# A layer norm cut into finer steps, its sums of squares taken later, and its scale and shift spread out, in an eight-core diffusion backbone

### What does this kernel compute?

```python
def layer_norm(x, g, b):
    xf = x.astype(jnp.float32)
    mu = jnp.mean(xf, axis=-1, keepdims=True)
    var = jnp.mean(jnp.square(xf - mu), axis=-1, keepdims=True)
    return ((xf - mu) * lax.rsqrt(var + LN_EPS) * g + b).astype(x.dtype)

for l in range(DEPTH):                                   # DEPTH = 4
    sh1, sc1, g1, sh2, sc2, g2 = ada_mod(cond, w_ada[l], b_ada[l])
    h = x * (1 + sc1) + sh1
    if l % 2 == 0:
        ...                                              # scan and gated MLP, then w_out_ab
    else:
        mix = fourier_mixer(h) @ w_out_c[j]
    x = layer_norm(DEEPNORM_ALPHA * x + g1 * mix, ln_g[l, 0], ln_b[l, 0])
    h = x * (1 + sc2) + sh2
    f = jnp.square(jax.nn.relu(h @ ffn_w1[l])) @ ffn_w2[l]
    x = layer_norm(DEEPNORM_ALPHA * x + g2 * f, ln_g[l, 1], ln_b[l, 1])
```

### What was edited?

The norm of a block becomes twelve steps that each yield: the remaining sums, the statistics, an empty step, the transposes, and eight single VectorE passes; the `HB` write of a pair of chunks comes one step after its second pass. Squares go to six chunks of `HB` instead of two, and their sums are taken three groups behind; the sums that are left at a block's end are taken in the first step of its norm, so after the next block's first group. `drive` counts only steps that ran. The scale and shift of `XS` are done one at a time by `trickle`: in the second half of w2, between the groups of w1, and in the odd mixer. An odd mixer starts before the last block's norm is done and drives it between its first matmuls; in the last layer blocks are stored as soon as they are finished.

```diff
@@ -420,13 +420,17 @@
         TT(B2T[:, slot], scp, bt, ALU.mult, [bMOD[l], bLN], [bG2[slot]])
         TT(B2T[:, slot], B2T[:, slot], sh, ALU.add, [bMOD[l], bG2[slot]], [bG2[slot]])
 
+    def trickle(n):
+        for _ in range(min(n, len(deferred))):
+            x_, g_, b_, buf_ = deferred.pop(0)
+            TS(x_, x_, g_, b_, ALU.mult, ALU.add, [buf_, bLN], [buf_])
+
     def flush_deferred():
-        for (x_, g_, b_, buf_) in deferred:
-            TS(x_, x_, g_, b_, ALU.mult, ALU.add, [buf_, bLN], [buf_])
-        del deferred[:]
+        trickle(len(deferred))
 
     stat = {}
     pend = []
+    NZ = 6
 
     def v2(ap):
         return ap.rearrange("p (a n) -> p a n", a=2)
@@ -438,11 +442,11 @@
             add(acc, v2(XS[:, 0, blk(b)]), v2(XS[:, 1, blk(b)]), ALU.add, [bXS[0][b], bXS[1][b]], bacc)
         elif dc > 1:
             add(acc, acc, v2(XS[:, dc, blk(b)]), ALU.add, bacc + [bXS[dc][b]], bacc)
-        zi = 4 + dc % 2
+        zi = 2 + dc % NZ
         ACT(HB[:, zi, blk(b)], XS[:, dc, blk(b)], AF.Square, [bXS[dc][b]], [bHB[zi][b]])
         pend.append((b, dc))
 
-    def ln_drain(keep=0):
+    def ln_sums(keep=0):
         while len(pend) > keep:
             b, dc = pend.pop(0)
             if dc == 0:
@@ -450,14 +454,16 @@
                 hold.add(banks.index(bk))
                 stat[b] = (bk, bb)
             bk, bb = stat[b]
-            zi = 4 + dc % 2
+            zi = 2 + dc % NZ
             for i in range(4):
                 c0 = b * 512 + i * 128
                 MMS(bk[:, i:i + 1], HB[:, zi, c0:c0 + 128], ONESB[:, 0:1], dc == 0 and i == 0, dc == KC - 1,
                     [bHB[zi][b], bONES], [bb])
 
     def ln_parts(li, b, g2slot):
-        ln_drain()
+        while any(p[0] == b for p in pend):
+            ln_sums(len(pend) - 1)
+        yield
         bk, bb = stat.pop(b)
         acc = HB[:, 0:2, blk(b)].bitcast(F32)
         bacc = [bHB[0][b], bHB[1][b]]
@@ -482,30 +489,41 @@
                 TR(tk[:, i * 128:(i + 1) * 128], s[:, c0 + i:c0 + i + 1].broadcast_to([128, 128]), IDENT[:], [bs, bIDENT], [tb])
         yield
         m = mcol(b)
-        for k0 in range(0, KC, 2):
-            xg = XS[:, k0:k0 + 2, blk(b)]
-            bx = [bXS[k0][b], bXS[k0 + 1][b]]
-            TT(xg, xg, rk[:].unsqueeze(1).broadcast_to([128, 2, 512]), ALU.mult, bx + [rb], bx)
-            TT(xg, xg, mk[:].unsqueeze(1).broadcast_to([128, 2, 512]), ALU.subtract, bx + [mb], bx)
+
+        def write_h(k0):
             for kc in (k0, k0 + 1):
                 x = XS[:, kc, blk(b)]
                 if li != 7:
                     ACT(HB[:, kc, blk(b)], x, AF.Identity, [bXS[kc][b], bG2[g2slot]], [bHB[kc][b]],
                         scale=G2T[:, g2slot, kc, m:m + 1], bias=B2T[:, g2slot, kc, m:m + 1])
                 deferred.append((x, LNG[:, li * 8 + kc:li * 8 + kc + 1], LNB[:, li * 8 + kc:li * 8 + kc + 1], bXS[kc][b]))
-            yield
-        hold.discard(banks.index(rk))
-        hold.discard(banks.index(mk))
+
+        for k0 in range(0, KC, 2):
+            xg = XS[:, k0:k0 + 2, blk(b)]
+            bx = [bXS[k0][b], bXS[k0 + 1][b]]
+            TT(xg, xg, rk[:].unsqueeze(1).broadcast_to([128, 2, 512]), ALU.mult, bx + [rb], bx)
+            yield
+            TT(xg, xg, mk[:].unsqueeze(1).broadcast_to([128, 2, 512]), ALU.subtract, bx + [mb], bx)
+            if k0 == KC - 2:
+                hold.discard(banks.index(rk))
+                hold.discard(banks.index(mk))
+            yield
+            write_h(k0)
 
     def drive(gens, n=1):
-        for _ in range(n):
-            if gens:
-                try:
-                    next(gens[0])
-                except StopIteration:
-                    gens.pop(0)
+        while n and gens:
+            try:
+                next(gens[0])
+                n -= 1
+            except StopIteration:
+                gens.pop(0)
 
     background = []
+
+    def drain_background():
+        while background:
+            drive(background)
+
 
     def zstep(bk, bb, l, which_g, dc, b):
         STT(XS[:, dc, blk(b)], bk[:], modsc(l, which_g, dc, mcol(b)), XS[:, dc, blk(b)], ALU.mult, ALU.add,
@@ -543,18 +561,12 @@
                        [bs_, bIN[kc][b]], [bb])
                 zstep(bk, bb, l, 2, dc, b)
                 ln_push(b, dc, PTT)
-                ln_drain(keep=1)
-                drive(background)
-
-        proj(0)
-        ln_drain()
-        background.append(ln_parts(li, 0, g2slot))
-        proj(1)
-        ln_drain()
-        background.append(ln_parts(li, 1, g2slot))
-        proj(2)
-        ln_drain()
-        background.append(ln_parts(li, 2, g2slot))
+                ln_sums(keep=3)
+                drive(background, 1 if dc < 4 else 2)
+
+        for b in range(NB):
+            proj(b)
+            background.append(ln_parts(li, b, g2slot))
 
     def run_interleaved(gens):
         gens = list(gens)
@@ -852,7 +864,6 @@
         DMA("sp", PD1, pd1[0], [], [bPD1])
         DMA("sp", PD1b, pd1[1], [], [bSlot[2], bSlot[3]])
         DMA("sp", PD2, pd2[:, :, :, :], [], [bPD2])
-        flush_deferred()
 
         def step1(t, ys):
             b = t // 4
@@ -867,6 +878,9 @@
 
         for t in range(8):
             step1(t, t)
+            drive(background, 2)
+            trickle(1)
+        drain_background()
         for tb in range(2):
             PDt = PD1 if tb == 0 else PD1b
             bPDt = [bPD1] if tb == 0 else [bSlot[2], bSlot[3]]
@@ -883,6 +897,8 @@
                         ACOPY(FB[:, 2 * g + kk, blk(tb)], bk[:], [bb], [bFB[2 * g + kk][tb]])
                     else:
                         VCOPY(FB[:, 2 * g + kk, blk(tb)], bk[:], [bb], [bFB[2 * g + kk][tb]])
+                    trickle(1)
+        flush_deferred()
         mark("  fnetU2_%d" % l)
         for t in range(8, 12):
             step1(t, t - 8)
@@ -926,6 +942,8 @@
                     STT(HID[:, fc, blk(b)], bk[:], 0.0, HID[:, fc, blk(b)], ALU.is_gt, ALU.mult, [bb, bHID[fc][b]], [bHID[fc][b]])
                     bb.r.pop("act", None)
                     drive(background)
+                    if fq > 1:
+                        trickle(1)
 
         def w1_load(fq):
             if fq < len(w1pre.get(l, ())):
@@ -945,8 +963,6 @@
         next(agen, None)
         for fq in range(2, 8):
             slv, bs_ = w1_load(fq)
-            if fq == 3:
-                flush_deferred()
             w1_groups(slv, bs_, fq, range(NB))
             next(agen, None)
         mark("  w2_%d" % l)
@@ -981,17 +997,16 @@
         for b in range(NB):
             for i, dc in enumerate(range(4, 8)):
                 w2_group(res[i][0], res[i][1], dc, b)
-                drive(background, 2)
-            ln_drain()
+                drive(background, (3, 5, 5, 0)[i])
+                if b and i > 1:
+                    trickle(4)
+                    if lastl and i == 3:
+                        out_block(b - 1)
             background.append(ln_parts(li2, b, 1))
-        if lastl:
-            flush_deferred()
-            out_block(0)
-            out_block(1)
         if l + 1 < DEPTH and (l + 1) % 2 == 0:
             even_pre(l + 1, (l + 1) // 2)
-        while background:
-            drive(background)
+        if lastl or (l + 1) % 2 == 0:
+            drain_background()
         if lastl:
             out_block(2)
```

### What did one profiled run look like?

How to read it: one execution, slowest core, us unless ns; L and a number is a source line. 1 busy time by engine, 2 the same in 40 slices (tenths; PEclk the granted TensorE clock), 3 DMA queues, 4 the chain that set the end, 5 groups by cost and what they waited for, 6 DMA issues and landing times.

```text
span 2500.9 us, 27169 instructions; the slowest of 8 cores (2484.1 to 2500.9 us)
## 1 busy us (share of the span) xinstructions
PE 2068.1 (83%) x11225; PEld 975.4 (39%) x11432; DVE 1140.5 (46%) x1685; ACT 771.7 (31%) x1167; POOL 177.0 (7%) x222
## 2 busy tenths in 40 slices
PE   1457879999879879999855687899998897999985
PEld 0123334444434434444421243444443343444442
DVE  0577555322371455322368856353225336442135
ACT  1575343310131343310138734332003124332000
POOL 0000310000000210000000013000000012000000
PEclk9678999999989999999977899999998899999997
DMA  9551116555040116445030211355513011222202
GB/s 205 93 101 20 34 34 104 99 102 102 1 122 14 21 34 111 96 98 102 17 59 0 36 34 34 68 102 102 101 34 88 35 34 34 51 51 51 51 1 102
DMA packets 25139, 161.16 MB, mean 64 GB/s; under 512 B 2868, under 2 KB 3252, under 8 KB 7864
## 3 DMA queue, kind: packets, MB, share of 16 engines
q0 software_dynamic: 19008, 135.54, 29.8%
q1 hardware_dynamic: 6008, 23.88, 2.7%
HBM read 288.60 MB, written 6.34 MB: 118 GB/s over the span
## 4 chain that ended last, share of the span: by engine, by line
PE 65%; DVE 16%; issue 9%; ACT 5%; DMA 4%; POOL 0%; another core or an unknown queue 0%; SPq 0%; DVEq 0%; ACTq 0%; POOLq 0%
PE pb L313 62%; DVE XS L331 6%; DVE BIG L346 2%; ACT HB L322 2%; DVE XS L346 2%; DMA XS<-xin 2%; ACT BIG L322 2%; DVE XS L337 2%; DVE BIG L331 1%; PE pb L316 1%; DVE BIG L710 1%; PE pb L319 1%; DMA RING<-ffn_w 1%; DMA RING<-w_ada 1%; ACT pb L322 0%
## 5 line engine op out<-in xcount | busy, mean ns | idle before, releaser
L313 PE MATMUL pb<-HB,RING 128*128 128x512 bf16 x3563 | 822.9, 390 | 55.1 <-ACT HB L322 12.9
L313 PE MATMUL pb<-BIG,RING 128*128 128x512 bf16 x3742 | 860.4, 384 | 6.5 <-issue 1.1
L313 PEld LDWEIGHTS pb<-HB,RING 128*128 128x128 bf16 x3648 | 362.1, 100 | 498.6 <-issue 59.5
L313 PEld LDWEIGHTS pb<-BIG,RING 128*128 128x128 bf16 x3840 | 369.1, 99 | 425.8 <-issue 22.3
L346 DVE SCALAR_TENSOR_TENSOR BIG<-pb,BIG 128x512 bf16<-128x512 f32 x384 | 262.1, 691 | 401.6 <-ACT BIG L322 377.8
L346 DVE SCALAR_TENSOR_TENSOR XS<-pb,MOD,XS 128x512 f32<-128x512 f32 x192 | 143.8, 750 | 605.8 <-PE pb L313 593.4
L322 ACT ACTIVATE BIG<-pb 128x512 bf16<-128x512 f32 (+1 forms) x432 | 255.9, 596 | 510.9 <-PE pb L313 465.5
L322 ACT ACTIVATE HB<-XS 128x512 bf16<-128x512 f32 x192 | 120.0, 627 | 719.2 <-DVE XS L346 680.2
L331 DVE TENSOR_TENSOR XS<-XS,pb 128x1024 f32<-128x1024 f32 x192 | 231.3, 1217 | 7.1 <-PE pb L319 3.5
L313 PE MATMUL pb<-BIG 128*128 128x512 bf16 (+2 forms) x584 | 131.2, 375 | 116.9 <-ACT BIG L325 107.1
L322 ACT ACTIVATE HB<-XS,B2T,G2T 128x512 bf16<-128x512 f32 x168 | 127.5, 806 | 146.3 <-DVE XS L331 146.3
(11 more groups left out here) (75 smaller groups left out, 968.0 us busy)
## 6 DMA issues: line engine op xcount, KB each, us to landing
RING<-ffn_w POOLq DMA_DIRECT2D x64, 1024.0 KB, 8.4
RING<-w_ada POOLq DMA_DIRECT2D x48, 1024.0 KB, 12.4
RING<-w_in_ab POOLq DMA_DIRECT2D x8, 1024.0 KB, 9.8
XS<-xin SPq DMA_DIRECT2D x8, 768.0 KB, 44.6
yout<-XS SPq DMA_DIRECT2D x12, 512.0 KB, 3.5
RING<-w_out_ab POOLq DMA_DIRECT2D x4, 1024.0 KB, 8.3
RING<-w_out_c POOLq DMA_DIRECT2D x4, 1024.0 KB, 8.5
BIG<-pd SPq DMA_DIRECT2D x2, 2048.0 KB, 10.0
```

Source lines behind the costliest of these rows:

```text
L313: P.add("pe", lambda e: e.matmul(out, lhsT=lhsT, rhs=rhs, start=start, stop=stop), reads, writes)
```

### How long did it take before?

| what | value |
|---|---|
| time, median of 3 | 2502.11 us (2499.97 to 2547.17) |
| profiled execution, its time | 2502.57 us |
| its span, slowest core | 2500.9 us (cores 2484.1 to 2500.9) |
| TensorE matmul busy | 2068.1 us, 83% |
| VectorE busy | 1140.5 us, 46% |
| ScalarE busy | 771.7 us, 31% |
| GpSimd busy | 177.0 us, 7% |
| share of the chain that ended last | PE 65%, DVE 16%, issue 9%, ACT 5%, DMA 4% |
| mean granted TensorE clock, core 4 | 0.930 |

### Faster or slower?

Faster: a run takes 5.5% less time than it did.

The changed kernel takes 2368.22 us (median); against the kernel before the ratio is 0.945, 95% interval 0.939 to 0.952. The profiled execution took 2368.04 us, with a span of 2366.5 us on its slowest core.

A forecast was written before the change was run, and what follows sets the result against it. TensorE was taken to bound the kernel, waiting around the norms on vector and scalar work. Gains of 52 + 20 + 24 + 7 + 8 = 111 us, less some 10 us, gave 2402 us, between 2375 and 2445.

The forecast's parts named there:

- the sums of squares: Out-projections and w2: TensorE's 94.6 us wait for ScalarE's squares; later sums take the square out of its way.
- the layer boundaries: Odd entries, layer 2's entry and the kernel's end: norm and scale-and-shift work moved; 24, 7 and 8 us gained.
- Out-projections: 52 us forecast: Four out-projections: about 55 us each where 68 stood, VectorE's 15.5 us a block remaining; 4 x 13 = 52 us gained.
- The 10 us taken off again: Out-projection's second half: norm passes, now two to a group, delay gated adds; some 10 us lost.
- Odd entries: 24 us forecast: Entering odd layers: DFT's first step runs between norm steps, 16 passes done earlier; about 12 us gained, twice.
- 10 more from w2: Second halves of w2: 5 us per layer off the same waits as in the out-projections, 20 us in all.
- Layer 2's entry and the end: 15 us forecast: 16 scale-and-shift passes leave each chain: 7 us at layer 2's entry; 8 us at the end, with two blocks stored earlier.
- The way to the other side: Out-projections and odd entry: VectorE's in-order queue is the true limit, waits only change name; near 2515 us, no separate chance.

The follow-up runs named there:

- the sums early again: Changed kernel with sums of squares taken as before (two buffers, one group behind, all at the block's end), finer steps and spreading kept: 2416.57 us, ratio 0.965.

### Why was the prediction right in direction and too small?

The forecast was 2402 us in a range of 2375 to 2445, 100 us of gain; 134 us came (ratio 0.945), just outside the range. The forecast named two of the places where TensorE waited, the sums of squares and the layer boundaries, and missed a third, the norm's passes at the start of w1. It credited the later sums with what they and the finer steps only do together, and it counted the finer steps as a cost.

**The main cause.** Two things stood in TensorE's way, and the change ends most of both. TensorE waited 94.6 us to sum squares that ScalarE had not yet written; taking the sums three groups later (the lag) is the main part of what brought that to 29.7. And the norm's passes and `HB` writes stood in bunches in the queues of VectorE and ScalarE, ahead of the evictions that free PSUM banks, so that TensorE waited 38.1 us for norm passes; one pass to a step, with the write a step late, brought that to 13.1. The lag put alone into the kernel before took 64 us off (2438.6 us). The changed kernel with only the lag taken out kept 86 us of gain (2416.6 us), with only the finer steps taken out 68 us (2434.0 us). Lag and finer steps together, with the scale and shift not spread out, took 118 us off (2384.4 us), and the spreading adds the last 16. Neither of the two is the main cause by itself, because each alone meets the other wait: with the lag alone the wait for squares fell from 94.6 to 5.0 us, and the wait for norm passes rose from 38.1 to 68.6; with the finer steps and no lag the wait for norm passes was 10.5 us, and the wait for squares 76.7.

**Out-projections: 52 us forecast, 55.6 measured.** The forecast summed VectorE's passes and gated adds to 15.5 us for a block, called that about the time of the block's matmuls, and so expected some 55 us; the four took 52 to 55 us each. TensorE is the limit by then, busy 48.6 of the first one's 52.4 us, and VectorE 36.6. But the forecast credited the lag with all of it. With the lag alone they took 59.3 us each; the finer steps took off the rest.

**The 10 us taken off again: the step that failed.** The forecast held that two norm passes to a group would delay gated adds, and so it counted the finer steps only as a cost of some 10 us. The delay is there: at the start of each w1 TensorE waits 3.1 us for squares whose gated adds stand behind such passes, 12.4 us in all. But taking the finer steps out cost 66 us, because they gain far more than that. What the sum left out is the start of w1, where before the norm's passes and writes and the evictions waited for one another in a ring of 5.15 us a group, and TensorE stood 9.3 us in each layer. No term of the sum priced that, though the trace of before has 38.1 us of waits for norm passes, the longest of them 9.3. Over the four layers w1 became 14.9 us shorter, and that while it took over the work that the lag carries across its border: with the finer steps and no lag it was 35.2 us shorter. Of the 66 us, the late write accounts for 16 (2384.1 us without it) and the splitting of the steps, with the new number of steps after each group, for the rest. By stages, the some 33 us by which the forecast fell short are 15 in w1, the 10 taken off, 11.5 at layer 2's entry and the end, and 4 in the out-projections; the odd entries gave 7.5 less than forecast.

**Odd entries: 24 us forecast, with 10 more from w2; 26.5 measured for both.** The overlap of the norm with the DFT, which the forecast valued most there, is worth nothing: with the norm finished ahead of the DFT again (drained), the kernel took 2356.5 us, not more than the changed kernel's 2368. The step that failed here is that VectorE's work was summed as if its order did not matter: the norm's passes now stand ahead of the evictions of the DFT's first step, which takes 31 to 35 us on all cores instead of 21 to 23 behind a drained norm. So it ended 34.7 to 42.2 us after w2's last matmul, against 33.0 with the norm drained first and 37.5 to 39.0 in the kernel before. Starting the DFT sooner gave back less than the longer step took. Which other part of the change took the drained entry from 39 to 33 us, no run shows by itself.

**Layer 2's entry and the end: 15 us forecast, with 10 from w2; 36.5 measured over both stretches.** With the scale and shift not spread out, the mixer lost 6.3 us, where the forecast had 7, and the end 4.3, where it had 8: eight of the sixteen passes at the end still stand in the chain. Most of the rest of these 36.5 us lies in w2. The forecast had taken 5 us a layer there, and layer 1's w2 alone became 11.3 us shorter: its waits for squares and for the statistics fell from 7.7 and 3.9 us to 2.3 and 1.9, and TensorE's granted clock rose from 0.97 to 0.99.

**The way to the other side**, in which waits only change their name, did happen in part: with the lag alone 30.5 of the 89.6 us came back as another wait, and on the odd entry the overlap gave nothing. It did not happen for the whole, because the finer steps shorten what stands ahead of an eviction and do not only move it.

The Trainium skill, in "Perfetto Trace Analysis", section "Optimizing Scalar/DVE Operations", says that where ScalarE and VectorE are not saturated but cause bubbles elsewhere, breaking up instructions may let work finish sooner. This case agrees in a weaker form: VectorE was busy 46% of the span, the instructions stayed as they were, and it was enough to break up the bunches in which they were queued.

### What carries over to other kernels?

Price a background task by what stands together in one queue ahead of the next eviction, not by its total work: a ring through two in-order queues (pass, write, square, eviction) costs its whole length for each group, 5.15 us here where TensorE makes a group in 1.7. When a wait is taken away, look for the next wait at the same engine before counting the gain; here two changes were worth 118 us together where the first alone gave 64. Before overlapping work with the start of a stage, check which evictions it will stand ahead of: here the stage began up to 9 us sooner and its first step took 8 to 14 us longer.

### What did the runs show of the hardware?

Waits cost more than their length, because TensorE's granted clock was lower after them. In the out-projection with the lag alone, eight matmuls took 3.55 us after 3.83 us of idling, at a granted clock of 0.53, and 1.89 us before, at 1.00: the lower of the two levels, 1.2 GHz, for nearly the whole stretch instead of 2.4. With the sums early again, after pauses of 1.04 and 2.79 us with only the four small matmuls of a sum between them, the next sixteen matmuls took 5.30 us at a granted clock of 0.67, where sixteen took 3.61 us later in that kernel, at 1.00. Many pauses did as much: in the DFT's first step, with the norm's passes between the evictions, the granted clock was 0.78 at the first odd entry and 0.71 at the second, after 10.7 and 3.0 us of idling; with the norm drained first it was 0.93 and 0.92, though about 11 us with little work for TensorE lay ahead there, too. The Trainium skill, in "TensorE: Matmul & The Clock Gate", section "What's actually happening", has the same two levels, with 1.2 GHz as the state after idling; the rows agree.

TensorE's busy time hardly tells of such a gain: it fell by 17.3 us, while the span fell by 134.4.
